# A two-layer encoder on eight cores: feed-forward weights cast from DRAM to DRAM ahead of use, and another order where a chunk begins

## What was changed

The weights of the feed-forward come in another layout. GpSimd copies each block from DRAM to DRAM with the cast to bf16: gate and up into the first four quarters of `wst`, the down weights into `wdb`. Layer 0's blocks are copied while the tiles of x are normed for the input projection, layer 1's during the down products of chunks 1, 2 and 3 of layer 0. The loads into the slots and of the down weights then read bf16, and the store of the plain quarters is gone. A slot's quarters are u0, g0, g1, u1, so that a slab of seven is a contiguous part of eight. In `sevenths` block 0's P7 moves ahead of its P6 and block 1's P1 behind its P6, the two sequences of banks begin at other numbers, and ScalarE and VectorE square and scale a chunk's last tile once the next chunk's first product has been taken. The parked tiles are stored and loaded one by one.

```diff
@@ -95,8 +95,8 @@
     "norm_g": [5, 128, D],
     "ev_w_in": [3, 8, 128, 512], "od_w_in": [3, 8, 128, 512],
     "ev_w_out": [8, 2, 128, 512], "od_w_out": [8, 2, 128, 512],
-    "ffn_wgu": [2, NJ, 4, 128, 512],
-    "ffn_wd": [2, NJ, 2, 128, 512],
+    "ffn_wgu": [2, NJ, 128, 4, 512],
+    "ffn_wd": [2, NJ, 128, D],
     "ev_conv": [6, 128, 512],
     "ev_conv_b": [1, 512],
     "ev_vec": [128, 3, 4],
@@ -118,7 +118,9 @@
     xr1 = nc.dram_tensor("xr1", [NT, 128, D], F32, kind="Internal").ap()
     xnat = nc.dram_tensor("xnat", [NT, 128, D], F32, kind="Internal").ap()
     hdr = nc.dram_tensor("hdr", [NT, 128, D], BF16, kind="Internal").ap()
-    wst = nc.dram_tensor("wst", [2, NJ, 128, 7, 512], BF16, kind="Internal").ap()
+
+    wst = nc.dram_tensor("wst", [2, NJ, 128, 8, 512], BF16, kind="Internal").ap()
+    wdb = nc.dram_tensor("wdb", [2, NJ, 128, D], BF16, kind="Internal").ap()
     parked = nc.dram_tensor("parked", [2, 128, 7, D], BF16, kind="Internal").ap()
     hop = nc.dram_tensor("hop", [2, NT, 128, D], BF16, kind="Internal").ap()
     cdr = nc.dram_tensor("cdr", [S, 512], BF16, kind="Internal").ap()
...
@@ -300,6 +302,7 @@
 
     WP, WA, WG = 0, 1, 2
     LN_GROUPS = [(2 * i, 2 * i + 2) for i in range(8)] + [(16, 20), (20, 24), (24, 28), (28, 32)]
+    BLOCK = ((1, 2), (0, 3))
     LN_LATE = (12, 13, 14, 15, 8, 9, 10, 11)
     LN_BEFORE = {2: 0, 3: 1, 4: 2, 5: 3, 8: 4, 6: 8, 9: 5, 7: 9, 10: 6, 11: 7}
     GATES = [(0, 0), (1, 0), (2, 0), (3, 0), (0, 1), (1, 1), (2, 1), (3, 1), (4, 0), (4, 1)]
@@ -536,7 +539,7 @@
                 b = take(1, ("gu", l, n, h, w), (mul if w else silu).at(l, n, h))
                 pe.wait_ge(wgu_ld[n % NSLOT].at(l, n), *[hT(l, t) for t in range(t0, t0 + 4)])
                 for kk in range(8):
-                    last = mm(ps[:, b, :], lhsT=wgu[l][:, n % NSLOT, w, kk, :], rhs=BIG[:, t0:t0 + 4, kk, :],
+                    last = mm(ps[:, b, :], lhsT=wgu[l][:, n % NSLOT, BLOCK[w][kk // 4], kk % 4, :], rhs=BIG[:, t0:t0 + 4, kk, :],
                               start=kk == 0, stop=kk == 7)
                 last.then_inc(*gu.to(l, n, h, w))
 
@@ -552,8 +555,8 @@
         def product(l, c, j, name):
 
             n, t0 = c * NJ + j, c * 8
-            w, s = {"P1": (0, None), "P2": (1, None), "P3": (2, 3), "P4": (4, None), "P5": (3, 0), "P6": (6, 1),
-                    "P7": (5, 2)}[name]
+            w, s = {"P1": (0, None), "P2": (1, None), "P3": (2, 3), "P4": (5, None), "P5": (4, 0), "P6": (6, 1),
+                    "P7": (3, 2)}[name]
             if name == "P1":
                 bank(j % 2, ("Y", l, n), mul.at(l, n, 0))
                 pe.wait_ge(wsl_ld[n % 3].at(l, n), *[hT(l, t) for t in range(t0, t0 + 8)])
@@ -581,21 +584,23 @@
         def sevenths(l, c):
 
             for j in range(NJ):
-                product(l, c, j, "P1")
+                if j != 1:
+                    product(l, c, j, "P1")
                 product(l, c, j, "P2")
                 for t in op_at(c, j, 1):
                     half_out_proj(l, t, 0)
-                if j:
-                    product(l, c, j - 1, "P3")
+                product(l, c, *((j - 1, "P3") if j else (0, "P7")))
                 product(l, c, j, "P6")
                 if j:
                     product(l, c, j - 1, "P4")
                 for t in op_at(c, j, 1):
                     half_out_proj(l, t, 1)
-                product(l, c, j, "P7")
+                product(l, c, *((j, "P7") if j else (1, "P1")))
                 product(l, c, j, "P5")
             bank_next[0] = 4
+            bank_next[0] = 4
             down(l, c, 0, {10: "P3", 16: "P4"})
+            bank_next[0] = 2
 
         def down(l, c, i, beside={}):
             t = c * 8 + i
@@ -631,6 +636,7 @@
                     if h == 1:
                         for t in op_at(c, j, 1):
                             out_proj(l, t)
+                bank_next[0] = 0 if l else 4
                 for i in range(8):
                     down(l, c, i)
                     if l == 0 and c == 0:
@@ -968,6 +974,8 @@
                 if j < NJ:
                     copy_out(l, c, j, "P1", first[l, c][j % 2][:],
                              *([mul.at(l, n - 2, 0)] if j > 1 else [mul.at(l, n - 1 - j, 1), sums_st[3].at(l, NJ - 3)]))
+                    if j == 0:
+                        square_ff(l, c * 8 - 1)
                     silu_of(l, c, j, 0)
                     copy_out(l, c, j, "P1 + P6", second[l, c][j % 2][:],
                              mul.at(l, n - 2, 1) if j > 1 else
@@ -999,11 +1007,11 @@
                                     ln_norm(4 + m)
                                 if j == 2 * m + 5:
                                     ln_norm(8 + m)
-                for i in range(11):
-                    if 2 <= i < 10 and not (l == 1 and c * 8 + i - 2 == NT - 1):
-                        square_ff(l, c * 8 + i - 2)
-                    if l == 0 and c == 0 and i < 8:
+                for i in range(8):
+                    if l == 0 and c == 0:
                         ln_silu(LN_LATE[i])
+                    if i < 7 or (l, c) == (0, 3):
+                        square_ff(l, c * 8 + i)
 
         before = {}
         prior = None
@@ -1374,12 +1382,18 @@
             dve.wait_ge(row_ld(l, "ff", t), dn.at(l, t, 1))
             tt(out=x, in0=x, in1=flat(b), op=ALU.add).then_inc(*added.to(l, "ff", t))
 
+        def scale_ff(l, t):
+            if l == 0:
+                scale(("mix", t), hbr[:, t % 2], row(0, "ff", t), gbc2[:], gscaled.at(2))
+            else:
+                scale(("fin", t), row(1, "ff", t), row(1, "ff", t), gfin[:], gscaled.at(4))
+
         def weight_sums(l, n):
 
 
             w = wgu[l][:, n % NSLOT]
-            g0, g1, u0, u1 = w[:, 0, 0:4, :], w[:, 0, 4:8, :], w[:, 1, 0:4, :], w[:, 1, 4:8, :]
-            dve.wait_ge(gu.at(l, n, 1, 1), parts_st[n % NSLOT].at(l, n))
+            u0, g0, g1, u1 = [w[:, i] for i in range(4)]
+            dve.wait_ge(gu.at(l, n, 1, 1))
             tt(out=g0, in0=u0, in1=g0, op=ALU.subtract).then_inc(*wsum.to(l, n, "T1"))
             tt(out=u0, in0=u1, in1=u0, op=ALU.subtract).then_inc(*wsum.to(l, n, "T3"))
             dve.wait_ge(wsum.at(l, n, "T3"))
@@ -1420,6 +1434,8 @@
                     gate_or_up(l, c, j - 1, "up 1", fourth[l, c][:], "P1 + P6 + P5", "P7")
                 if j < NJ:
                     gate_or_up(l, c, j, "gate 0", first[l, c][j % 2][:], "P1", "P2")
+                    if j == 0:
+                        scale_ff(l, c * 8 - 1)
                     for t in op_at(c, j, 1):
                         add_half(l, t, 0)
                 if j:
@@ -1506,10 +1522,8 @@
                     if l == 1 and t == NT - 1:
                         break
                     add_ff(l, t)
-                    if l == 0:
-                        scale(("mix", t), hbr[:, t % 2], row(0, "ff", t), gbc2[:], gscaled.at(2))
-                    else:
-                        scale(("fin", t), row(1, "ff", t), row(1, "ff", t), gfin[:], gscaled.at(4))
+                    if i < 7 or c == 3:
+                        scale_ff(l, t)
 
 
         memset(silw[:], 0.0).then_inc(*init.to("silw"))
@@ -1736,6 +1750,12 @@
             pool.wait_ge(lsum.at(n))
             tt(out=o, in0=o, in1=cst2[:, 0, 0:m], op=ALU.pow).then_inc(*lroot.to(n))
 
+        def cast(l, j):
+
+            if 0 <= j < NJ:
+                dma(out=wst[l, j][:, 0:4], in_=T["ffn_wgu"][l, j]).then_inc(*cast_st[l].to())
+                dma(out=wdb[l, j], in_=T["ffn_wd"][l, j]).then_inc(*down_st[l].to())
+
         def fetch(l, n):
 
             if n >= NJ:
@@ -1747,8 +1767,10 @@
                 pool.wait_ge(cvm.at(2 * s + 1, 1))
             else:
                 pool.wait_ge(fgm.at(3, 7))
-            o, i = halves(wgu[l][:, s].rearrange("p a b c -> p (a b c)"), T["ffn_wgu"][l, n % NJ])
-            dma(out=o, in_=i).then_inc(*wgu_ld[s].to(l, n))
+            if n < NSLOT:
+                pool.wait_ge(cast_st[l].at())
+            dma(out=wgu[l][:, s].rearrange("p a k q -> p (a k q)"),
+                in_=wst[l, n][:, 0:4].rearrange("p a n -> p (a n)")).then_inc(*wgu_ld[s].to(l, n))
 
         def fetch_sums(l, n):
 
@@ -1760,7 +1782,7 @@
             if s == 2:
                 pool.wait_ge((park_st.at(l), prod.at(l, 2 * NJ - 1, "P4"), opm.at(l, NT - 1, None, 1))[c - 1])
             dma(out=wsl[l, c][s][:].rearrange("p a k q -> p (a k q)"),
-                in_=wst[l, n % NJ].rearrange("p a n -> p (a n)")).then_inc(*wsl_ld[s].to(l, n))
+                in_=wst[l, n % NJ][:, 1:8].rearrange("p a n -> p (a n)")).then_inc(*wsl_ld[s].to(l, n))
 
         def fetch_down(l, j):
             if l == 0 and j >= 6:
@@ -1771,8 +1793,8 @@
                 pool.wait_ge(vnp.at(NT - 1))
             else:
                 pool.wait_ge(fgm.at(3, 7))
-            o, i = halves(wd[:, j, :], T["ffn_wd"][l, j])
-            dma(out=o, in_=i).then_inc(*wd_ld[wd_group(l, j)].to(l))
+            pool.wait_ge(down_st[l].at())
```

(54 more changed lines are left out.)

## What the kernel has to compute

```python
D_MODEL, BATCH, SEQ, D_FF = 1024, 8, 4096, 2816

def swiglu(h, w_gate, w_up, w_down):
    return (jax.nn.silu(h @ w_gate) * (h @ w_up)) @ w_down

for l in range(2):
    h = rmsnorm(x, mix_norm_g[l])
    x = x + mixer[l](h, ...)      # l 0: convolution and pooling; l 1: Fourier and spatial gating
    h = rmsnorm(x, ffn_norm_g[l])
    x = x + swiglu(h, ffn_w_gate[l], ffn_w_up[l], ffn_w_down[l])
return rmsnorm(x, final_norm_g)
```

## The kernel as it stood

| what | before |
|---|---|
| time, median of 3 runs | 2571.02 us |
| the profiled execution's own time | 2566.51 us |
| its span, slowest core | 2565.3 us |
| PE busy | 2462.5 us (96%) |
| DVE busy | 1389.7 us (54%) |
| ACT busy | 889.6 us (35%) |
| POOL busy | 388.9 us (15%) |
| mean granted TensorE clock, core 6 | 0.981 |
| DMA moved | 423.59 MB, mean 165 GB/s |
| queue of GpSimd (q0) | 173.32 MB, 29.2% of 16 engines |
| queue of SyncE (q1) | 243.13 MB, 27.9% of 16 engines |

### One profiled run, no edit

How to read it: one execution, slowest core, us unless ns; L and a number is a source line. 1 busy time by engine, 2 the same in 40 slices (tenths; PEclk the granted TensorE clock), 3 DMA queues, 4 the chain that set the end, 5 groups by cost and what they waited for, 6 DMA issues and landing times.

```text
span 2565.3 us, 37696 instructions; the slowest of 8 cores (2549.8 to 2565.3 us)
## 1 busy us (share of the span) xinstructions
PE 2462.5 (96%) x12447; PEld 1161.2 (45%) x12447; DVE 1389.7 (54%) x2162; ACT 889.6 (35%) x1535; POOL 388.9 (15%) x708
## 2 busy tenths in 40 slices
PE   8999998899999999999999999889999999999998
PEld 5555443344444444444444475334444444444444
DVE  4376667724663566277255675445256636653542
ACT  4555542123441343144133364111144314422431
POOL 3110222201110011000023531111001001100000
PEclk9999999999999999999999999999999999999999
DMA  8413799954656566374651467999356535643422
GB/s 174 105 50 67 183 227 231 231 193 154 213 171 215 168 205 198 129 215 144 152 150 34 112 117 201 228 231 235 127 182 213 185 131 189 211 162 115 155 103 99
DMA packets 196688, 423.59 MB, mean 165 GB/s; under 512 B 18689, under 2 KB 119825, under 8 KB 195858
## 3 DMA queue, kind: packets, MB, share of 16 engines
q0 software_dynamic: 72800, 173.32, 29.2%
q1 hardware_dynamic: 118658, 243.13, 27.9%
q10 hardware_dynamic: 5040, 4.73, 0.6%
HBM read 333.30 MB, written 136.31 MB: 183 GB/s over the span
## 4 chain that ended last, share of the span: by engine, by line
PE 83%; DMA 12%; issue 2%; DVE 1%; ACT 1%; POOL 0%; SPq 0%; DVEq 0%; POOLq 0%; ACTq 0%
PE ps L577 30%; PE ps L610 24%; DMA wgu<-ffn_wgu 5%; PE ps L539 4%; PE ps L549 4%; DMA wst<-wgu 4%; PE ps L469 4%; PE ps L528 3%; PE ps L477 2%; PE ps L725 2%; PE ps L751 2%; PE ps L743 2%; DMA wsl<-wst 1%; PE ps L490 1%; DMA wd<-ffn_wd 1%
## 5 line engine op out<-in xcount | busy, mean ns | idle before, releaser
L610 PE MATMUL ps<-wd,gT 128*128 128x512 bf16 x2816 | 614.2, 380 | 6.1 <-DMA wd<-ffn_wd 6.1
L577 PE MATMUL ps<-hs,wsl 128*128 128x512 bf16 x2112 | 503.6, 381 | 2.4 <-ACT second L955 2.0
L610 PEld LDWEIGHTS ps<-wd,gT 128*128 128x128 bf16 x2816 | 275.6, 98 | 338.3 <-issue 9.0
L577 PE MATMUL ps<-BIG,wsl 128*128 128x512 bf16 x1584 | 389.6, 382 | 20.2 <-issue 16.1
L539 PE MATMUL ps<-BIG,wgu 128*128 128x512 bf16 x1408 | 325.6, 392 | 41.8 <-DMA wgu<-ffn_wgu 41.8
L577 PEld LDWEIGHTS ps<-hs,wsl 128*128 128x128 bf16 x2112 | 205.6, 98 | 259.8 <-issue 29.4
L858 ACT ACTIVATE hb<-xr 128x1024 bf16<-128x1024 f32 x111 | 117.4, 1057 | 578.0 <-DVE xr L1375 452.1
L577 PEld LDWEIGHTS ps<-BIG,wsl 128*128 128x128 bf16 x1584 | 154.2, 98 | 212.5 <-issue 33.3
L539 PEld LDWEIGHTS ps<-BIG,wgu 128*128 128x128 bf16 x1408 | 140.3, 101 | 220.4 <-issue 69.0
L1762 POOL DMA_DIRECT2D wsl<-wst x132 | 72.5, 550 | 844.8 <-PE ps L577 789.8
L1375 DVE TENSOR_TENSOR xr<-xr,ps 128x1024 f32<-128x1024 f32 x63 | 76.9, 1220 | 215.9 <-PE ps L610 198.7
(11 more groups left out here) (202 smaller groups left out, 2837.1 us busy)
## 6 DMA issues: line engine op xcount, KB each, us to landing
wsl<-wst POOLq DMA_DIRECT2D x132, 896.0 KB, 5.5
xr<-xr SPq DMA_DIRECT2D x59, 512.0 KB, 4.7
wgu<-ffn_wgu POOLq DMA_DIRECT2D x44, 512.0 KB, 10.6
wst<-wgu SPq DMA_DIRECT2D x44, 512.0 KB, 8.1
xr<-xres SPq DMA_DIRECT2D x32, 512.0 KB, 4.6
xnat<-xr SPq DMA_DIRECT2D x32, 512.0 KB, 3.2
out<-xr SPq DMA_DIRECT2D x31, 512.0 KB, 2.9
xr<-x SPq DMA_DIRECT2D x30, 512.0 KB, 5.4
```

The costliest lines, as they stand in the source:

```text
L577: last = mm(o, lhsT=wsl[l, c][n % 3][:, w, kk, :], rhs=h, start=kk == 0 and name in ("P1", "P2", "P7"), stop=kk == 3, skip_group_check=nam ...
L610: last = mm(ps[:, b + nh, :], lhsT=gT[:, j, i * 128:(i + 1) * 128], rhs=wd[:, j, nh * 512:(nh + 1) * 512], start=j == js[0], stop=j == js[-1])
```

## Forecast, written ahead of the run

TensorE, busy 96% of the span, was taken to bound the kernel. Gains of 42, 15 and about 11 us, together 68, less 8 us lost, gave net 60 us: 2511 us, range 2478 to 2552.

## Measured

The edit cost 1.5% of the run time.

| | time, median | ratio to before, fast runs | 95% interval |
|---|---|---|---|
| before | 2570.05 us | | |
| changed | 2610.82 us | 1.0147 | 1.0109 to 1.0185 |

The change made the kernel 1.5% slower. In both kernels one run of four (2859 and 2887 us) had the cores of a die at a lower clock for the whole run; the ratio leaves such runs out, here and in the experiments.

What follows compares the result with a forecast made beforehand.

Steps and rivals of the forecast that it cites:

- 68 us gained: Whole kernel: 42 us of chunk 0 idle time, 15 us from a higher clock and about 11 us at chunk beginnings.
- the loss term: Layer 0's copies in the input projections, layer 1's in the down products beside row loads and stores: 8 us lost.
- a DMA share of 0.48 in a down stage: Down products, where layer 1's copies fall eight at a time: DMA stands at 0.48 there, beside row loads and stores.
- The strongest way that I named against the forecast: Copies saturate DMA, x and residual rows arrive late, 3 us stalls for some 25 tiles: 2580 us; no chance of its own.
- 57 were forecast: Both chunks 0: 42 of 52.8 us idle go, and a clock from 0.94 to about 0.975 gives 15 us.
- the 230 us that I took for chunk 0 of layer 0: Layer 0's chunk 0 stage: taken as 230 us long, with TensorE busy 199.54 us of it.
- the 30.5 us idle: TensorE's idle time in layer 0's chunk 0 stage, 230 less 199.54 us, part of the 52.8 us idle.
- the 11 us of the forecast: Chunk beginnings: the new order gives back about 11 of the 16.1 us that TensorE waits there.

## Looking back

### Why the prediction was wrong

The forecast was 60 us faster, 2511 us, with 68 us gained and 8 us lost. The kernel took 2611 us. In what follows chunk 0 is the first of the four chunks of a layer's feed-forward, in which DMA bound the kernel before; the down products are the last part of each chunk, a down stage; and a slab is the seven quarters of a block's weights, stored in DRAM, that the later chunks load.

**The main cause is the price of the DRAM-to-DRAM copies.** With layer 1's copies left out and all else kept (layer 1 then computes with layer 0's weights), the changed kernel took 2542.7 us in place of 2610.8: these 22 blocks cost 68 us, where the forecast had 8 us for both layers. Layer 0's copies made the part before its chunk 0 longer, 329.7 us in place of 287.6; with layer 0 loaded from f32 again it was 291.2. The five stages that hold layer 0's or layer 1's copies or stand right behind them grew by 101 us in the mean over the cores, against 71 us that the rest gave back. With rows of the slab in DRAM 9216 bytes apart, the kernel with the new order and no copies took 0.986 of the time before, with the copies and their bf16 loads 1.007: net, the copies cost 2.1% there. With rows of 8192 bytes, as the change has them, these two kernels came to 1.016 and 1.015: there the copies cost no more than they gave, because without them chunk 0 is bound by DMA and the row length slows it (below). So leaving out all copies would not have made this kernel faster without longer rows, while the kernel with layer 1's alone left out took 0.989 of the time before.

**The step that failed was the loss term.** I wrote that the same f32 bytes are now read elsewhere, beside row loads and stores, and gave 8 us for it without a price for a copy or a count of the room. Measured, layer 0's copies cost 38 us ahead of chunk 0 (329.7 against 291.2), and layer 1's cost 65 us from chunk 1 of layer 0 to the mixer of layer 1. Price and room are both in the traces. On core 1, the transfers of GpSimd's queue took 26.1% of the time of the 16 DMA engines in the 286 us before chunk 0, and take 67.8% of 333 us in the changed kernel: 151 us more of all 16 engines, for 18.0 MB more landed, or 119 GB/s. The kernel before had 50% of 286 us free, 143 us, and not all of it before the output weights are wanted. For layer 1's copies the three down stages had 34 + 45 + 26 = 105 us free (DMA shares 0.54, 0.41 and 0.65 of 75, 76 and 73 us), for a load of 155 us (that queue took 35.7% of core 1's 2610 us, and 30.9% of 2513 us with these copies left out). Neither place could hold what was put there. I took a DMA share of 0.48 in a down stage for room enough, and did not divide.

**A copy does not save the transfer, it adds one.** In layer 0's chunk 0 GpSimd's queue fell from 51.8% of 225 us to 26.1% of 197 us, and SyncE's from 46.3% to 39.6%: 65 and 26 us of engine time saved. Ahead of it 151 us were spent. By this count the weights of layer 0 cost the engines about 60 us more than before.

**What the loss looks like.** The strongest way that I named against the forecast, DMA engines full of copies and rows late at each tile, 25 stalls of 3 us and 2580 us, has the right cause in the down stages and the wrong place for the stalls. The forecast gave a time within 2% of before, where the measured 1.5% lies, a chance of 0.34, and one over 2% slower 0.08; its range ended at 2552 us. The stores of normed tiles landed in 15.2 us in place of 2.0 and those of the residual in 11.6 in place of 3.2. The tiles' adds fell behind the down products, which ran on, and TensorE paid at the next chunk's start, on core 1 up to 11 us idle at a time. It paid in clock too: on that core chunk 2 of layer 0 took 192 us in place of 166 for the same 759 products, 18 us of it idle time and 8 us a lower granted clock (0.92 in place of 1.00). What I had not seen is that ahead of chunk 0 it is a single load, the output weights, that ends last: it landed 67 us after its issue, and TensorE waited 29.7 us. Ahead of chunk 0 the clock was 0.92 in place of 0.99 on core 1, and TensorE was busy 281 us in place of 272 for the same products. Sending that load through SyncE's queue did not help (landed in 61 us, the part ahead of chunk 0 at 348 us), with the DMA engines at a share of 0.99 to 1.00 around it. The Trainium skill, page "DMA: Bandwidth & Descriptors", section "Issuing engines are not separate DMA queues", says that transfers that ScalarE, SyncE or GpSimd issues run on the same 16 DMA engines and interleave. By that rule another queue brings no bandwidth, and the trace agrees with its 61 us.

**Bytes or burst.** With the same 22 copies spread one to every third block of the chunks, the kernel took 1.006 of the time before in place of 1.015, and 47 of the 65 us stayed. In those chunks the DMA shares of before (0.58, 0.60 and 0.53 of 169, 166 and 140 us on core 1) leave about 200 us free, enough on average. TensorE still waited 27 us for slabs on the slowest core and 20 us for ScalarE's copies out of PSUM, so an average share is no proof of room where a slab is due every 7.5 us (165 us for 22 blocks). Whether these slab loads stood behind a copy in GpSimd's queue or shared the engines with it was not tried.

**The gain came out right in total, 71 us against 68, by luck: its parts were off both ways.** The two chunks 0 gave 20.6 + 25.8 = 46 us where 57 were forecast. Part of that is a misread window: the 230 us that I took for chunk 0 of layer 0 hold its first 10 us of down products, and 5.7 of the 30.5 us idle stand there. The new order at chunk beginnings gave more than the 11 us of the forecast: with no copies in the kernel and rows of 9216 bytes, the stages other than chunk 0 and what comes before layer 0's chunk 0 fell by 30 us in total, 2.7 of them in each of five down stages, those of chunks 1 and 2 in layer 0 and of chunks 0 to 2 in layer 1. I had counted only the idle time booked to "issue" at those places.

**The layout had a part that I did not name.** The slab's rows in DRAM became 8192 bytes long, from 7168. With f32 loads and no copies the kernel was slower than before, 2623.9 us (ratio 1.016); rows of 9216 bytes made it 2542.2 us (0.986). In the changed kernel the same edit gave 17 us (2593.6 in place of 2610.8), a smaller gain; its chunk 0 has DMA to spare. Even so the kernel stays 0.65% slower than before, so the layout adds to the loss and does not make it alone. Rows of 7168 bytes were not tried with the new layout.

### What to carry to other kernels

Before moving transfers into a stage, price them in time of the DMA engines (the queue's share times the length of the window, per byte) and set that against the free share of the stage, with what is due in it; a stage with DMA at 0.5 is not free. A wait on the critical engine that goes away when work is moved has to be set against what the moved work delays, and here that showed up one stage later, at the first buffer that had to be free. When a layout changes with a schedule, run the schedule alone and the layout alone: here one number, the row length in DRAM, hid a gain of 1.4%.

### What the runs showed of the hardware

- Stores into a DRAM slab with rows of 8192 bytes were slow under load. With f32 loads and no copies, chunk 0 had the DMA engines at 0.95 and moved 189 GB/s on core 3, and the stores of the sums (512 KB) landed in 10 to 13 us by the core. With rows of 9216 bytes and nothing else changed that core moved 228 GB/s at 0.90, and these stores landed in 8 to 10 us by the core. The cores were hit unevenly: spans from 2541 to 2614 us, and with 9216 from 2528 to 2541 us. What in the memory causes it no run here shows.
- A copy with a cast from f32 to bf16, both sides in DRAM, took 151 us of all 16 DMA engines for 18.0 MB landed in layer 0 and 155 us for 17.3 MB in layer 1, 119 and 111 GB/s. In the 30 us in which hardly anything else ran (240 to 270 us) the engines stood at 1.02 and moved 110 GB/s.
- TensorE's granted clock on core 1 in the part before chunk 0 was 0.92 with the 29.7 us wait in it and 0.99 without; in the stretch from 240 to 280 us, mostly idle, it was 0.64. At the beginning of chunk 2, with 7.2 us idle before 857 us and 10.7 us up to 871 us, it was 0.50 from 857 to 872 us and 0.80 in the next 28 us; the eight products at 871 us took 3.57 us, eight at 888 us took 1.89 us.
